# The opening of a five-layer kernel: half a weight block first, the norm's sum kept in a PSUM bank, GpSimd left to the weights

## What was changed

The first weight block comes in two transfers of 128x512, each with its own split; its first half is split by ScalarE and VectorE, its second half by ScalarE and GpSimd. The parameters come over ScalarE's queue, and the table that ScalarE needs later is loaded at the start. Each chunk of `x` is rounded, squared and added in one go: the running sum lies in a PSUM bank, all additions are VectorE's, and GpSimd has none. Block 1 is split before the last square, block 2 after it. Five matmuls on zeros run before the first product. Blocks 1 and 2 are asked for earlier among the loads, the constants later.

```diff
-            fetch(PRM[:, 0:n1], prm[:, 0:n1], prm_in, "prm")
+            step("fetch_act", PRM[:, 0:n1], prm[:, 0:n1], prm_in, "prm", ())
+            step("tables")
             fetch(X[:, 0, :], xin[0, :, :], x_in[0], ("x", 0))
+            fetch(RAW[:, 0, 0:512], wst[0, :, 0:512], first_in, "raw_first")
             load_block()
             for k in range(1, 8):
                 fetch(X[:, k, :], xin[k, :, :], x_in[k], ("x", k))
+                if k == 4:
+                    load_block()
+            load_block()
             fetch(CST[:, 0:384], cst[:, 0:384], cst_in, "cst")
-            load_block()
-            load_block()
...
             norm = new_norm("norm_mix")
+            z, bank = tiles.get(), banks.get()
+            cleared = step("clear", z.ap, ())
+            i = step("warm", bank.ap, (), z.ap[:, 0:128], z.ap[:, 0:256], (cleared, "zero"), 5)
...
+            total = banks.get()
+            norm["sq"] = tiles.get()
             for k in range(8):
-                norm_chunk(norm, k, ("x", k), "prm", first=True)
+                first_chunk(norm, k)
                 if k == 0:
+                    step("split_first")
+                if k in (1, 7):
                     split_block()
+                first_square(norm, k, total)
+            total.done(norm["sum"])
+            split_block()
...
+            # ScalarE
+            def split_first(i):
+                w.wait_ge(*at("raw_first"))
+                e.activation(WH[:, 0, 0:512], RAW[:, 0, 0:512], ACT.Copy).then_inc(*did(hi_made, "hi_first"))
...
+            def first_chunk(i, k, gain, x_in):
+                w.wait_ge(*at("prm"))
+                w.wait_ge(*at(x_in))
+                e.activation(XH[:, k, :], X[:, k, :], ACT.Copy, scale=gain).then_inc(*did(act_made, (i, "hi")))
+
+            def first_square(i, k, s, s_free, bank, sq, total):
+                for event in s_free:
+                    w.wait_ge(*at(event))
+                e.activation(s, X[:, k, :], ACT.Square).then_inc(*did(act_made, (i, "sq")))
...
+            # VectorE
+            def split_first(i):
+                w.wait_ge(*at("hi_first"))
+                e.tensor_tensor(WL[:, 0, 0:512], RAW[:, 0, 0:512], WH[:, 0, 0:512].bitcast(f32), SUB).then_inc(
+                    *did(dve_made, "lo_first"))
+
+            def first_chunk(i, k, gain, x_in):
+                w.wait_ge(*at((i, "hi")))
+                e.scalar_tensor_tensor(XL[:, k, :], X[:, k, :], gain, XH[:, k, :].bitcast(f32), MUL, SUB).then_inc(
+                    *did(dve_made, (i, "lo")))
+
+            def first_square(i, k, s, s_free, bank, sq, total):
+                if k:
+                    w.wait_ge(*at((i, "sq")))
+                    w.wait_ge(*at(total))
+                    e.tensor_tensor(sq if k == 7 else bank, bank, s, ADD).then_inc(*did(dve_made, (i, "sum")))
...
             # GpSimd
-            def norm_chunk(i, k, gain, x_made, first, s, s_free, sq, total):
-                if first and k % 2:
-                    w.wait_ge(*at((i, "sq")))
-                    w.wait_ge(*at(total))
-                    e.tensor_tensor(sq, sq, s, ADD).then_inc(*did(pool_made, (i, "sum")))
```

More of the change, by code:

```diff
@@ L186, in build @@
         gw_in, w1_in, w2_in, swap_in = sem("gw_in"), sem("w1_in"), sem("w2_in"), sem("swap_in")
+        first_in = sem("first_in")
         fours_in, fours_in2 = sem("fours_in"), sem("fours_in2")
@@ L390, in new_norm, with norm_chunk @@
                 return {"gain": lambda k: pcol(name, first + k), "mv": [], "z": None}
-            def norm_chunk(n, k, *x_made, first=False):
+            def norm_chunk(n, k, *x_made):
                 s = tiles.get()
@@ L395, in norm_chunk @@
                     n["sq"] = s
-                i = step("norm_chunk", k, n["gain"](k), x_made, first, s.ap, s.free, n["sq"].ap, n.get("sum"))
+                i = step("norm_chunk", k, n["gain"](k), x_made, s.ap, s.free, n["sq"].ap, n.get("sum"))
                 n["mv"].append((XH[:, k, :], XL[:, k, :], (i, "lo")))
@@ L402, in norm_chunk, with first_chunk, first_square @@
                     s.done(n["sum"])
+            def first_chunk(n, k):
+                i = step("first_chunk", k, n["gain"](k), ("x", k))
+                n["mv"].append((XH[:, k, :], XL[:, k, :], (i, "lo")))
+            def first_square(n, k, bank):
+                s = tiles.get() if k else bank
+                i = step("first_square", k, s.ap, s.free, bank.ap, n["sq"].ap, n.get("sum"))
+                if k:
+                    s.done((i, "sum"))
+                n["sum"] = (i, "sum" if k else "sq")
             def norm_stats(n):
@@ L535, in walk @@
             norm = new_norm("norm_mix")
+            z, bank = tiles.get(), banks.get()
+            cleared = step("clear", z.ap, ())
+            i = step("warm", bank.ap, (), z.ap[:, 0:128], z.ap[:, 0:256], (cleared, "zero"), 5)
+            bank.done((i, "mm"))
+            z.done((i, "mm"))
+            total = banks.get()
+            norm["sq"] = tiles.get()
             for k in range(8):
-                norm_chunk(norm, k, ("x", k), "prm", first=True)
+                first_chunk(norm, k)
                 if k == 0:
+                    step("split_first")
+                if k in (1, 7):
                     split_block()
+                first_square(norm, k, total)
+            total.done(norm["sum"])
+            split_block()
             fetch(W1, cmpw1, w1_in, "w1", norm["sum"], norm["mv"][7][2])
@@ L943, in keep_warm @@
                 bank = banks.get()
-                i = step("warm", bank.ap, bank.free, n)
+                i = step("warm", bank.ap, bank.free, ones, mask[:, 0:T], "cst2", n)
                 bank.done((i, "mm"))
@@ L1446, in mac @@
                     w.wait_ge(*at(event))
-                w.wait_ge(*at(("lo", b)))
+                w.wait_ge(*at("lo_first" if b == 0 and j < 4 else ("lo", b)))
                 e.matmul(o, wh, h, start=first, stop=False)
@@ L1666, in singles, with warm @@
                     e.matmul(bk, dgs[j], pad[:, j:j + T], start=j == 0, stop=False)
-            def warm(i, bank, free, n):
+            def warm(i, bank, free, h, x, made, n):
                 for event in free:
                     w.wait_ge(*at(event))
-                w.wait_ge(*at("cst2"))
+                w.wait_ge(*at(made))
                 for _ in range(n):
-                    t = e.matmul(bank, ones, mask[:, 0:T], start=True, stop=True)
+                    t = e.matmul(bank[:, 0:x.shape[1]], h, x, start=True, stop=True)
                 t.then_inc(*did(pe_made, (i, "mm")))
@@ L1737, in split_block @@
                     w.wait_ge(*at(("used", b - NSPLIT)))
+                if b == 0:
+                    e.activation(WH[:, 0, 512:1024], RAW[:, 0, 512:1024], ACT.Copy).then_inc(*did(hi_made, ("hi", 0)))
+                    return
                 e.activation(WH[:, b % NSPLIT, :], RAW[:, b % NRAW, :], ACT.Copy).then_inc(*did(hi_made, ("hi", b)))
@@ L1742, in split_to, with norm_chunk @@
                 e.activation(HH[:, k, :], src, ACT.Copy).then_inc(*did(act_made, (i, "hi")))
-            def norm_chunk(i, k, gain, x_made, first, s, s_free, sq, total):
+            def norm_chunk(i, k, gain, x_made, s, s_free, sq, total):
                 for event in x_made:
                     w.wait_ge(*at(event))
-                x = X[:, k, :]
-                if first:
-                    e.activation(XH[:, k, :], x, ACT.Copy, scale=gain).then_inc(*did(act_made, (i, "hi")))
                 for event in s_free:
                     w.wait_ge(*at(event))
-                e.activation(s, x, ACT.Square).then_inc(*did(act_made, (i, "sq")))
+                e.activation(s, X[:, k, :], ACT.Square).then_inc(*did(act_made, (i, "sq")))
[6 more added lines that the diff above has]
+                    w.wait_ge(*at(event))
+                e.activation(s, X[:, k, :], ACT.Square).then_inc(*did(act_made, (i, "sq")))
             def rsqrt(i, rs, rs_free, acc, made, mat, n, bank, bank_free):
@@ L2017, in scalar @@
             walk(dict(
-                fetch_act=fetch_act, split_block=split_block, split_to=split_to, norm_chunk=norm_chunk, rsqrt=rsqrt, square=square,
+                fetch_act=fetch_act, split_first=split_first, split_block=split_block, first_chunk=first_chunk,
+                first_square=first_square, split_to=split_to, norm_chunk=norm_chunk, rsqrt=rsqrt, square=square,
                 two_squares=two_squares, to_tokens=to_tokens, pair_scores=pair_scores, pair_turn=pair_turn, nat_scores=nat_scores, nat_turn=nat_turn, sigmoid=sigmoid, gelu=gelu,
@@ L2040, in clear, with norm_chunk @@
                 e.memset(o, 0.0).then_inc(*did(dve_made, (i, "zero")))
-            def norm_chunk(i, k, gain, x_made, first, s, s_free, sq, total):
+            def norm_chunk(i, k, gain, x_made, s, s_free, sq, total):
                 x = X[:, k, :]
[L2044 to L2047, removed]
+                for event in x_made:
+                    w.wait_ge(*at(event))
```

(18 more changed lines are left out.)

## What the kernel has to compute

```python
def rms_norm(x, g):
    xf = x.astype(jnp.float32)
    y = xf * lax.rsqrt(jnp.mean(xf * xf, axis=-1, keepdims=True) + RMS_EPS)
    return (y * g.astype(jnp.float32)).astype(x.dtype)

def first_block(x, norm_mix, w_in, ...):
        z = rms_norm(x, norm_mix[l]) @ w_in[l]
        ...
        x = x + mixed @ w_out[l]
        gu = rms_norm(x, norm_ffn[l]) @ w_gate_up[l]
        x = x + (jax.nn.silu(gu[..., :D_FF]) * gu[..., D_FF:]) @ w_down[l]
    return x
```

## Baseline

| | us |
|---|---|
| time, median of 3 runs (lowest, highest) | 3140.34 (3138.67, 3141.34) |
| profiled execution: its own time | 3137.19 |
| profiled execution: span | 3135.4 |
| TensorE busy in the span | 3090.5 |
| GpSimd, `WL` of one block, mean in the first 60 us | 2.387 |
| GpSimd, one addition to the norm's sum, mean | 1.674 |
| VectorE, `XL` of one chunk, mean of 8 (first and last of them) | 1.303 (0.75, 0.74) |
| VectorE, one addition to the norm's sum, mean | 0.679 |
| ScalarE, `XH` of one chunk, mean | 0.711 |
| ScalarE, square of one chunk, mean | 0.613 |
| ScalarE, `WH` of one block, mean in the first 60 us | 1.047 |

### Its profile

How to read it: one execution, slowest core, us unless ns; L and a number is a source line. 1 busy time by engine, 2 the same in 40 slices (tenths; PEclk the granted TensorE clock), 3 DMA queues, 4 the chain that set the end, 5 groups by cost and what they waited for, 6 DMA issues and landing times.

```text
span 3135.4 us, 35691 instructions
## 1 busy us (share of the span) xinstructions
PE 3090.5 (99%) x14211; PEld 2460.1 (78%) x14211; DVE 1417.5 (45%) x2640; ACT 1275.0 (41%) x1972; POOL 1505.2 (48%) x738
## 2 busy tenths in 40 slices
PE   8999999999999999999999999999999999999999
PEld 5667888875788887778888888888888887588887
DVE  5564111188633345445343544423534358753433
ACT  5463222256433335554333333323433336643332
POOL 3224544566454553334545534444454557545544
PEclk9999999999999999999999999999999999999999
DMA  5212333345233333222333322222333335333232
GB/s 187 78 41 88 101 94 98 98 122 129 81 101 92 97 101 105 91 84 91 101 94 94 104 84 81 81 81 74 93 103 94 95 100 132 101 100 101 88 101 87
DMA packets 89893, 303.10 MB, mean 97 GB/s; under 512 B 10112, under 2 KB 10368, under 8 KB 89600
## 3 DMA queue, kind: packets, MB, share of 16 engines
q1 hardware_dynamic: 89152, 299.77, 31.7%
q10 hardware_dynamic: 576, 1.06, 0.1%
HBM read 281.42 MB, written 2.10 MB: 90 GB/s over the span
## 4 chain that ended last, share of the span: by engine, by line
PE 88%; DVE 8%; ACT 2%; DMA 1%; issue 1%; SPq 0%; POOL 0%; DVEq 0%; ACTq 0%; POOLq 0%
PE PS L1448 26%; PE PS L1450 26%; PE PS L1449 26%; DVE XL L2049 1%; DVE PS L2327 1%; DVE XH L2047 1%; PE PS L1634 1%; PE PS L1471 1%; PE PS L1462 1%; PE PS L1460 1%; PE PS L1461 1%; PE PS L1475 1%; DMA PT<-PD 1%; DVE X L2059 1%; PE PS L1527 1%
## 5 line engine op out<-in xcount | busy, mean ns | idle before, releaser
L2485 POOL TENSOR_TENSOR WL<-RAW,WH 128x1024 fp32r<-128x1024 f32 x504 | 1213.1, 2409 | 1247.4 <-ACT WH L1738 1247.1
L1448 PE MATMUL PS<-XH,WH 128*128 128x512 f32 x2640 | 1057.7, 401 | 13.5 <-POOL WL L2485 11.8
L1450 PE MATMUL PS<-XH,WL 128*128 128x512 f32 x2640 | 1030.7, 390 | 0.0
L1449 PE MATMUL PS<-XL,WH 128*128 128x512 f32 x2640 | 1030.0, 390 | 0.0
L1738 ACT ACTIVATE WH<-RAW 128x1024 fp32r<-128x1024 f32 x504 | 529.0, 1051 | 448.9 <-PE PS L1450 436.4
L1448 PEld LDWEIGHTS PS<-XH,WH 128*128 128x128 f32 x2640 | 497.0, 188 | 150.7 <-issue 42.6
L1449 PEld LDWEIGHTS PS<-XL,WH 128*128 128x128 f32 x2640 | 497.1, 188 | 107.4 <-issue 8.6
L1450 PEld LDWEIGHTS PS<-XH,WL 128*128 128x128 f32 x2640 | 496.6, 188 | 105.5
L1448 PE MATMUL PS<-HH,WH 128*128 128x512 f32 x1264 | 493.6, 390 | 10.1 <-POOL WL L2485 5.7
L1450 PE MATMUL PS<-HH,WL 128*128 128x512 f32 x1264 | 491.9, 389 | 0.0
L1449 PE MATMUL PS<-HL,WH 128*128 128x512 f32 x1264 | 491.8, 389 | 0.0
(11 more groups left out here) (259 smaller groups left out, 2378.2 us busy)
## 6 DMA issues: line engine op xcount, KB each, us to landing
RAW<-wst SPq DMA_DIRECT2D x504, 512.0 KB, 3.6
PT<-PD SPq DMA_DIRECT2D x32, 260.0 KB, 5.0
BI<-natb SPq DMA_DIRECT2D x16, 384.0 KB, 4.4
PT<-PD SPq DMA_DIRECT2D x20, 258.0 KB, 4.8
X<-xin SPq DMA_DIRECT2D x16, 256.0 KB, 4.9
PT<-PD SPq DMA_DIRECT2D x8, 262.0 KB, 4.8
X<-cmpw SPq DMA_DIRECT2D x1, 2048.0 KB, 8.7
out<-X SPq DMA_DIRECT2D x8, 256.0 KB, 2.0
```

What stands on the lines that cost most here:

```text
L1448: e.matmul(o, wh, h, start=first, stop=False)
L1449: e.matmul(o, wh, l, start=False, stop=False)
L1450: t = e.matmul(o, wl, h, start=False, stop=last)
L2485: e.tensor_tensor(WL[:, b % NSPLIT, :], RAW[:, b % NRAW, :], WH[:, b % NSPLIT, :].bitcast(f32), SUB).then_inc(*did(lo_made, ("lo", b)))
```

## On the chip

The edit hardly moved the run time (-0.13%).

The changed kernel takes 3133.59 us (median of 22 runs, 3131.95 to 3139.11), the kernel before 3137.79 us (22 runs, 3135.93 to 3141.34). The ratio is 0.9987 with a 95% interval of 0.9981 to 0.9993: about 4.1 us faster, between 2.2 and 6.0. (The 3140.34 us given for the kernel before was the median of its first three runs.)

A forecast was written before the change was run, and what follows sets the result against it. TensorE was taken as the limit from about 42 us, so only its opening idling could be won: 3.2 us at block two plus 1.6 us at the third, 4.8 in all, likeliest gain 4.5, giving 3135.8 us (3133.2 to 3138.6).

The forecast's parts named there:

- The second chunk of `x`: In the opening: it lands no earlier than the 6.6 us before, since as many bytes stand before it.
- The first product: TensorE's opening: with half a block the products begin at about 5.5 us; these 3.6 us are mostly lost again.
- The sum: The norm's sum of squares in the opening: ends at 17 us instead of 19.6.
- the end of the last residual: VectorE's last residual of x in the opening: 16.3 us instead of 18.4.
- the second block's start on TensorE: TensorE begins the second weight block near 18.7 us instead of 21.9, a gain of 3.2 us.
- the wait for the third block: TensorE's 1.6 us wait for the third weight block goes, because that block is split ahead.
- VectorE's step per chunk: From 6.5 us VectorE needs about 1.3 to 1.4 us per chunk: 0.74 residual, 0.68 addition, overlapping.
- Half a block: First weight block's first half: products begin earlier but still end with the last residual, so 3.6 us are mostly lost.
- The warm-up: Matmuls on zeros before the first product: what they gain is mostly lost again.
- what the head norm gives back: Head norm stalling TensorE at 40.65 us: moves up 2.6 us, more without GpSimd meetings; otherwise gives back about 2 us.
- The likeliest case: Whole kernel: TensorE 4.8 us ahead in the opening, a gain of 4.5 us, time 3135.8 us.
- The named way to a slower end: GpSimd's 2.4 us pass on the second block starts just before the last residual, delaying the norm: 3142.5 us; slower 0.03.

## Review

### Why the prediction was right, and where it missed

The main cause of the measured gain: GpSimd no longer adds to the first norm's sum of squares. VectorE's last residual of `x` is done at 16.47 us instead of 18.41 and the sum at 17.19 instead of 19.55, and the matmul that adds the squares over the partitions starts 2.35 us earlier (17.34 instead of 19.69 us). From there a chain, most of it VectorE's steps for the forget gate, leads to the first head norm, a matmul at which TensorE waits (at 40.65 us before). With the additions given back to GpSimd, and block 1's split behind them, the sum ended where it had (19.55 us) and only 0.79 of the 3.14 us at that head norm remained. The two parts add up in the traces: the forget gate's reciprocal starts at 25.11 us instead of 27.46 (2.35 us), and the operation after it is no longer held by a second GpSimd pass (0.79 us more), since one weight block more is split ahead. The measured 4.1 us (2.2 to 6.0) contain the traced 3.14; the remaining 1 us lies inside the interval, and no row shows a place for it: the lead is still 3.15 us at 187 us.

- The gain was put at 4.5 us and measured as 4.1 (2.2 to 6.0): right in direction and size. That the two stand so close is in part luck, as the trace accounts for 3.14 us. The time was put at 3135.8 us and is 3133.59, because the kernel before itself stands at 3137.79 us over 22 runs and not at the 3140.34 of three.
- The second chunk of `x` was to land no earlier, since as many bytes stand before it: it landed at 6.94 us (6.62 before).
- The first product was put at about 5.5 us and came at 6.23: TensorE waited for VectorE's residual of the half weight block (5.40 to 6.08 us). Nothing hung on it.
- The sum was put at 17 us, the end of the last residual at 16.3, the second block's start on TensorE at 18.7, and the wait for the third block was to go: measured 17.19, 16.47, 18.75, and no wait. VectorE's step per chunk, put at 1.3 to 1.4 us, is 1.26 (residuals at 14.47 and 15.73 us).
- Half a block was to gain nothing in itself. With the whole block in one transfer and GpSimd's pass on block 1 held behind the last residual, the first product came at 8.57 us instead of 6.23 and the head norm at 37.47 instead of 37.51, though the second chunk was begun 0.54 us earlier in that execution. The warm-up was called worthless too. In the change's trace the products from 10.22 us on followed each other by 0.43 us in spite of it, until 13.8 us (by 0.24 us at 8.86 us); with the forget gate's reciprocal cut, in an execution where they kept to 0.23 and 0.24 us there, TensorE waited the same 0.30 us for the last residual. So the slower products there cost nothing, but the warm-up was not taken out in a run of its own.
- The term that was mis-sized is what the head norm gives back. The likeliest case had TensorE 4.8 us ahead and let it keep nearly all; about 2 us were named as lost if the VectorE steps behind the norm still met GpSimd. Of the two steps that had met it, one still did: the product at 30.82 us takes 2.83 us beside GpSimd's pass from 30.70 us, as it took 2.75 before. TensorE reached the head norm 4.2 us earlier (its wait began at 35.80 instead of 40.01 us). It was 3.15 us ahead at the second block, lost 0.81 by a longer wait for the gates' sigmoid (the matmuls behind it start at 21.98 instead of 24.32 us), and won 1.87 where the wait at the third block is gone. It then waited 1.71 instead of 0.64 us, which leaves 3.14. With the reciprocal cut from 3.35 to 0.42 us the wait fell to 0.39 and the gain there rose to 4.81 us, 0.35 of it from an earlier second chunk.
- The named way to a slower end, GpSimd's pass on block 1 starting just ahead of the last residual, is real and missed the change by 0.30 us. The kernel before with only its sum changed ran into it: residual 2.26 us, sum at 19.34, no gain (3138.34 against 3137.99 us). The price of 2 us over the kernel before was not seen: with the first block whole, where it also happened, the head norm's matmul at 39.65 us was still ahead of the 40.65 before. So it takes most or all of the gain away, but in neither of these two kernels did it add 2 us to the time.

### What to carry to other kernels

Ask of each pass on VectorE whether a GpSimd pass runs at that moment: here a residual of 0.74 us that began 0.64 us behind the start of GpSimd's pass took 2.26 us, and a reordering that looked complete won nothing (3138.34 against 3137.99 us) with the long GpSimd pass ahead of the last short VectorE pass. Where that order decides, write it down as a wait: here one wait on GpSimd, with the first block whole, put the head norm at 37.47 us, where the second transfer and the split of the first block had put it (37.51) by a margin of 0.30 us that no wait in the program secures. And a gain on the engine that is the limit is worth only what its next wait leaves of it: look for the next wait first.

### What the runs showed of the hardware

- What VectorE's passes took beside GpSimd's. A VectorE residual (a scalar_tensor_tensor) with both tensors in SBUF took 0.73 to 0.75 us alone and 2.25, 2.26 and 2.84 us when GpSimd's pass on a block had begun 0.84, 0.64 and 0.38 us before it; the one of 2.26 us ended at 18.73 us, behind the end of that pass (18.19). The last residual of the change began 0.30 us ahead of GpSimd's pass and took 0.74 us. An addition with one input in a PSUM bank took 0.68 to 0.69 us inside such a pass, the same addition with both in SBUF 2.85 us (0.68 us alone). A tensor_scalar with a single input in SBUF, the one behind the reciprocal, took 1.28 us beside GpSimd's pass and 0.41 us without it.
- What GpSimd's passes took beside VectorE's: its two passes on blocks 1 and 2 took 5.04 us in the change and 5.43 us with the sum in SBUF, against 4.72 where they began behind VectorE's last residual.
- The steps of TensorE's products in the opening were not the same in every execution. In the profiled execution of the change TensorE was busy with the warm-up from 1.49 to 6.12 us. The first product still took 0.56 us to the next (6.23 and 6.79), as the first one of the kernel before did, which begins after 9.13 us without work (0.57 us: 9.13 and 9.70); the matmuls at 8.86 and 9.10 us stand 0.24 us apart. After two idle times, 1.03 us up to 8.52 and 0.73 us up to 10.22, the granted clock in the stretch from 10 to 15 us was 0.66, and the steps were 0.43 us (10.71 and 11.14) until 13.8 us. In the kernel with the reciprocal cut, whose opening is the same, idle times of 1.21 and 0.73 us followed the warm-up, the granted clock in that stretch was 1.00 and the steps were 0.23 to 0.24 us (10.21 and 10.44). So behind the same warm-up, with nearly the same idle times, the clock fell in one execution and not in the other. In the kernel before, with a granted clock of 1.00 in that stretch, the steps turned from 0.43 to 0.23 us at about 13.7 us, nearly the moment at which those of the changed kernel did.
